# Moving weight roundings, a copy and the steps of the layer borders in a hand-ordered eight-layer kernel

## The diff under test

Six kinds of places are rewritten; PE's products, their number and the transfers stay as they are.

1. Borders: a root of one column whose result isn't used stands ahead of the first squares on ACT; `spread(0)` comes before the second tile's squares of x, those of the third before the last tile's; on DVE `split(0)` comes before `normed(1)`.
2. GLA: the copy `lowT` comes before two roundings and four modulation steps on DVE.
3. SGU: ACT rounds up to two chunks short of `ahead(b)` before each evacuation and the last two behind it; DVE rounds two fewer before V1's statistics, and the rounding before the operand splits moves behind the fourth. The first four operands go to `sgu0d`, a region over space that is free by then, instead of `hT_hi` and `hT_lo`.
4. FOX: four roundings leave the place before the first softmax unit and go into units 9, 17, 25 and 33. The out-projection waits for operands chunk by chunk and takes tiles 0 and 1 first; the modulation's sums use other banks.
5. ATT: two roundings move from before the evacuation of v to the first units.
6. DN: four roundings move from before the evacuation of mk and mv (ACT) and the gate's end (DVE) to the first four levels of head 0.

```diff
@@ trans_act
             act_feed(f + 1)
+            a.activation(stat[:, 63:64], eps[:], ACT.Sqrt)
             squares(0)
             xsquares(0)
             squares(1)
+            spread(0)
             xsquares(1)
-            spread(0)
             squares(2)
             spread(1)
+            xsquares(2)
             squares(3)
-            xsquares(2)
             act_feed(f + 2)
@@ trans_dve
             post(1)
+            split(0)
             normed(1)
-            split(0)
             post(2)
@@ gla_layer, dve
                 dve_paced(i + 1, V0.last + 1, 0, 20, 3)
+                v.wait_ge(small.mm, 2 * j + 1)
+                v.tensor_copy(r.lowT[:], PS[0:GRANK, 1, :]).then_inc(q.lowTd, 1)
                 dve_feed(ahead(Q))
                 dve_mod(i + 1, 20, 24)
-                v.wait_ge(small.mm, 2 * j + 1)
-                v.tensor_copy(r.lowT[:], PS[0:GRANK, 1, :]).then_inc(q.lowTd, 1)
@@ sgu_layer
+            dead = region(f"sgu{j}d", hi=([P, 4, S], F32R), lo=([P, 4, S], F32R))
+            q.operand = lambda k: (dead.hi[:, k, :], dead.lo[:, k, :]) if k < 4 else (hT_hi[:, k, :], hT_lo[:, k, :])
@@ sgu_layer, act
                 for n, b in enumerate(wb):
-                    act_feed(ahead(b))
+                    act_feed(ahead(b) - 2)
                     a.wait_ge(w_used, b.last + 1)
...
                         a.activation(r.zt[:], src, ACT.Silu).then_inc(ps_evac, 1)
+                    act_feed(ahead(b))
                     if b is V1:
@@ sgu_layer, dve
-                dve_feed(ahead(V1))
+                dve_feed(ahead(V1) - 2)
                 v.wait_ge(ps_evac, V1.ev)
...
                 dve_paced(i + 1, ahead(Z1) - 3, 41, 47, 2)
                 dve_mod(i + 1, 47, 48)
-                dve_feed(ahead(Z1))
-                v.wait_ge(w_used, Z1.last + 1)
                 v.wait_ge(q.us, 1)
                 v.wait_ge(q.gated, KT)
                 for k in range(KT):
-                    u = r.usT[:, k, :]
+                    u, (hi, lo) = r.usT[:, k, :], q.operand(k)
                     if k >= 4:
                         if k == 4:
+                            dve_feed(ahead(Z1))
+                            v.wait_ge(w_used, Z1.last + 1)
                             v.wait_ge(ps_evac, Z1.ev)
                         then_dve(v.tensor_tensor(u, u, r.zt[:, k - 4, :], ALU.mult))
-                    then_dve(v.tensor_copy(hT_hi[:, k, :], u))
-                    v.tensor_tensor(hT_lo[:, k, :], u, hT_hi[:, k, :].bitcast(F32), ALU.subtract).then_inc(q.os, 1)
-                    if k == 3:
+                    then_dve(v.tensor_copy(hi, u))
+                    v.tensor_tensor(lo, u, hi.bitcast(F32), ALU.subtract).then_inc(q.os, 1)
+                    if k == 5:
                         dve_modfin(i + 1, (0, 1, 2))
@@ fox_layer
-            q.a_hi, q.a_lo, q.out_ready = hT_hi, hT_lo, None
+            q.a_hi, q.a_lo, q.out_ready = hT_hi, hT_lo, lambda c: (q.os, os_at + CK * c + CK)
+            q.tiles, q.rest, q.mod_bank = ((0, 1), (2, 3)), (q.os, os_at + KT), 4
@@ fox_layer, pe
                 def finish():
-                    pe_mod(i + 1, (0, 1, 2))
+                    t_.wait_ge(q.os, os_at + KT)
+                    pe_mod(i + 1, (4, 5, 7))
...
-                t_.wait_ge(q.os, os_at + KT)
@@ fox_layer, dve
-                dve_feed(ahead(wb[-1]))
...
                     if u >= 1:
                         scale(u - 1)
+                    if u in (9, 17, 25, 33):
+                        dve_feed(wb[-1].last + 2 + u // 8 - 1)
@@ att_layer
-            FEED_AT = {1: kv.first + 1, 16: kv.first + 2, 17: kv.first + 3, 18: qm.first, 19: qm.first + 1, 27: qm.first + 2,
+            FEED_AT = {0: kv.first - 1, 1: kv.first, 2: kv.first + 1, 16: kv.first + 2, 17: kv.first + 3, 18: qm.first, 19: qm.first + 1, 27: qm.first + 2,
@@ att_layer, act
                 def block_done(b):
-                    act_feed(ahead(b))
+                    act_feed(ahead(b) - (2 if b is v0 else 0))
                     a.wait_ge(w_used, b.last + 1)
@@ att_layer, dve
-                for b in wb[1:4]:
-                    dve_feed(ahead(b))
+                dve_feed(ahead(v0) - 2)
@@ dn_layer, act
-                act_feed(ahead(kv))
                 a.wait_ge(w_used, kv.last + 1)
...
+                        if h == 0 and lv <= TT:
+                            act_feed(kv.last + 1 + lv)
@@ dn_layer, dve
-                dve_feed(ahead(kv))
                 v.wait_ge(lens.root, 2)
...
                         if h < NH:
                             level_dve(h, lv)
+                        if h == 0 and lv <= TT:
+                            dve_feed(kv.last + 1 + lv)
```

More of the change, by code:

```diff
@@ L1791, in dve @@
                 dve_feed(ob.first + NS - 1)
-                dve_modfin(i + 1, (0, 1, 2))
+                dve_modfin(i + 1, (4, 5, 7))
             return Group(q=q, load=load, pe=pe, act=act, pool=pool, dve=dve)
```

## What the kernel has to compute

```
first_block, i = 0..3:                       # gated linear attention, spatial gating, forgetting attention, gla again
    shift, scale, gate = split(silu(c) @ w_mod[i] + b_mod[i], 3)
    h = rms_norm(x, norm_pre_g[i]) * (1 + scale) + shift
    o = mixer(h)                             # GLA0, SGU, FOX, GLA1
    x = x + gate * rms_norm(o, norm_post_g[i])
second block, twice:                         # banded attention (ATT), then delta rule (DN), both with memory attention
    x = x + rms_norm(mixer(rms_norm(x, g_pre), mem), g_post)
    x = x + rms_norm(ffn(rms_norm(x, h_pre)), h_post)      # FFN0 after ATT, FFN1 after DN

sgu_mixer:  u, v, z = split(h @ w_in, 3);  u = gelu(u);  v = layer_norm(gelu(v))
            return (u * (w_causal @ v + b_s) * silu(z)) @ w_out
```

## Where the time went without the edit

| | us |
|---|---|
| median of 3 runs | 2621.15 |
| range of the runs | 2619.12 to 2624.45 |
| the profiled execution | 2616.78 |
| its span on the core | 2614.8 |

### Its profile

The page is one execution under the profiler, slowest core; times in us unless marked ns, Lnnn a source line. Parts: engine busy times, 40 slices in busy tenths (PEclk is TensorE's granted clock), DMA queues, the critical chain, the costliest instruction groups (busy, mean ns, idle before and its releaser), DMA issues.

```text
span 2614.8 us, 32587 instructions
## 1 busy us (share of the span) xinstructions
PE 2468.4 (94%) x12787; PEld 2001.7 (77%) x12787; DVE 1390.6 (53%) x2380; ACT 1056.6 (40%) x1994; POOL 264.1 (10%) x420
## 2 busy tenths in 40 slices
PE   6998999999988999999989999999998999999998
PEld 4677778778645778788768888888876888888887
DVE  3587676554475666653255333325866884533322
ACT  4455442342554546453454222215245652422212
POOL 3243021011000023100000000001001110000000
PEclk9999999999989999999989999999997999999999
DMA  6522375346311322142112333233321001333322
GB/s 240 187 83 78 104 250 168 96 159 194 97 45 40 119 93 65 48 135 73 44 39 73 109 97 97 93 98 105 97 92 39 21 5 33 97 97 97 97 97 73
DMA packets 152624, 253.29 MB, mean 97 GB/s; under 512 B 15663, under 2 KB 72314, under 8 KB 151449
## 3 DMA queue, kind: packets, MB, share of 16 engines
q1 hardware_dynamic: 135408, 201.25, 24.4%
q0 software_dynamic: 14816, 48.31, 5.5%
q10 hardware_dynamic: 2249, 1.65, 0.2%
HBM read 248.99 MB, written 5.32 MB: 97 GB/s over the span
## 4 chain that ended last, share of the span: by engine, by line
PE 75%; DVE 11%; ACT 8%; DMA 3%; issue 3%; SPq 0%; DVEq 0%; ACTq 0%
PE PS L220 21%; PE PS L222 20%; PE PS L221 20%; ACT tmp L757 1%; PE PS L996 1%; DVE x L813 1%; DMA mraw<-in_w_mod 1%; DMA hT_a<-in_w_mod 1%; PE PS L2443 1%; DVE w_lo L212 1%; PE PS L2448 1%; PE PS L1652 1%; PE PS L1851 1%; DVE gla_E L1234 1%; PE PS L1639 1%
## 5 line engine op out<-in xcount | busy, mean ns | idle before, releaser
L212 DVE TENSOR_TENSOR w_lo<-w_raw,w_hi 128x1024 fp32r<-128x1024 f32 (+1 forms) x344 | 412.2, 1207 | 697.0 <-ACT w_hi L205 695.9
L205 ACT ACTIVATE w_hi<-w_raw 128x1024 fp32r<-128x1024 f32 (+1 forms) x344 | 356.2, 1045 | 929.5 <-DMA w_raw<-in_ffn_w_gate_up 304.5
L220 PE MATMUL PS<-hT_hi,w_hi 128*128 128x512 f32 (+1 forms) x1728 | 659.2, 381 | 21.6 <-DVE hT_lo L825 12.2
L221 PE MATMUL PS<-hT_lo,w_hi 128*128 128x512 f32 (+1 forms) x1728 | 650.8, 377 | 0.0
L222 PE MATMUL PS<-hT_hi,w_lo 128*128 128x512 f32 (+1 forms) x1728 | 650.7, 377 | 0.0
L220 PEld LDWEIGHTS PS<-hT_hi,w_hi 128*128 128x128 f32 x1728 | 329.6, 191 | 87.0 <-issue 19.8
L222 PEld LDWEIGHTS PS<-hT_hi,w_lo 128*128 128x128 f32 x1728 | 329.7, 191 | 58.9
L221 PEld LDWEIGHTS PS<-hT_lo,w_hi 128*128 128x128 f32 x1728 | 329.9, 191 | 55.7 <-issue 0.2
L220 PE MATMUL PS<-w_hi,hT_hi 128*128 128x512 f32 (+1 forms) x640 | 257.9, 403 | 24.6 <-DVE hT_lo L825 10.4
L222 PE MATMUL PS<-w_hi,hT_lo 128*128 128x512 f32 (+1 forms) x640 | 249.6, 390 | 0.0
L221 PE MATMUL PS<-w_lo,hT_hi 128*128 128x512 f32 (+1 forms) x640 | 249.6, 390 | 0.0
(11 more groups left out here) (628 smaller groups left out, 3334.0 us busy)
## 6 DMA issues: line engine op xcount, KB each, us to landing
w_raw<-in_ffn_w_gate_up SPq DMA_DIRECT2D x176, 256.0 KB, 3.1
mraw<-in_w_mod POOLq DMA_DIRECT2D x160, 256.0 KB, 4.0
w_raw<-in_gla_w_in SPq DMA_DIRECT2D x48, 512.0 KB, 4.7
w_raw<-in_ffn_w_down SPq DMA_DIRECT2D x44, 512.0 KB, 3.7
w_raw<-in_fox_w_in SPq DMA_DIRECT2D x32, 512.0 KB, 3.9
w_raw<-in_sgu_w_in SPq DMA_DIRECT2D x24, 512.0 KB, 4.9
w_raw<-in_dn_w_in SPq DMA_DIRECT2D x24, 512.0 KB, 3.6
w_raw<-in_gla_w_out SPq DMA_DIRECT2D x16, 512.0 KB, 4.6
```

What stands on the lines that cost most here:

```text
L205: nc.scalar.activation(w_hi[:, n % NS, :, 0:m], w_raw[:, n % NS, :, 0:m], ACT.Copy).then_inc(w_hidone, 1)
L212: nc.vector.tensor_tensor(w_lo[:, n % NS, :, 0:m], w_raw[:, n % NS, :, 0:m], w_hi[:, n % NS, :, 0:m].bitcast(F32), ALU.subtract).then_inc( ...
L220: nc.tensor.matmul(o, l_hi, r_hi, start=start, stop=False)
L221: nc.tensor.matmul(o, l_hi, r_lo, start=False, stop=False)
```

## A guess before measuring

PE, busy 94% of the span, was taken as the bound, losing time only to waits and half clock. Terms 14.8 + 6.4 - 4.3 + 3.0 + 3.5 + 1.4 = 24.8 us gave 2592.0, offset to 2596; range 2583 to 2611.

## Measured

Faster: a run takes 0.79% less time than it did.

| | median, us | range of the runs | beside it, before | ratio, 95% interval |
|---|---|---|---|---|
| changed kernel | 2598.51 (5 runs) | 2593.59 to 2603.30 | 2619.12 | 0.9921 [0.9899, 0.9944] |
| the same program, on another chip | 2594.91 (4 runs) | 2592.11 to 2598.51 | 2618.13 | 0.9910 [0.9897, 0.9923] |

The account below looks back on a forecast made before the run.

Parts of the forecast that it names:

- Borders, 14.8: Seven layer borders: 2.0 us gained at each of three token borders, 2.5 at three by halves, 1.3 at the seventh.
- -1.28 us at the head of the chain: Layer borders: a dummy root lets the square root's table load run while PE still computes the last tile.
- the clock stays low: Rival, chance 0.20: waits shorten but half-clock stretches stay at halves borders, lowT, ATT and DN; 13.3 us less gain, 2609.
- the slower case: Rival, chance 0.05: second transposes wait for all of spread(0) and split(0), seven borders lose 19.6 us; 2631.
- The drain: Rival, chance 0.03: about 1.4 us of drain added to each table load, six borders give 8 us more; 2588.
- lowT, 6.4: First gated layer: moving the copy ahead gains 3.9 us of PE's 4.74-us wait plus 2.5 of clock.
- SGU, -4.3: SGU: 1.6 us gained at the first u and z parts, 5.9 lost at the last z part.
- E + 8.8: SGU's last z border: operand splits done 8.8 us after E, the end of PE's last z matmul.
- FOX, 3.0: FOX: net 0.4 us from moving four roundings into units, 2.6 at the out-projection's start, 0.6 of it clock.
- 0.7 each: FOX's softmax units: each of four moved roundings costs 0.7 us, 2.8 in all, bounds 0 and 4.6.
- ATT, 3.5: ATT: two roundings moved behind the first units remove the 2.5-us att_nd wait, most clock loss returns; range 1.5 to 4.2.
- DN, 1.4: DN: 1.9 us at the evacuations plus 2.5 of clock, less 3.0 for four roundings in the first head's levels.

Follow-up runs that it names:

- the borders alone: Kernel before with only the border part of the change (dummy root, spread(0), split(0) and xsquares(2) earlier): 2595.03 us, ratio 0.9913.
- the root alone: Kernel before with only the dummy square root ahead of the first squares, no other border step moved: 2613.72 us, ratio 0.9994.
- the first profile: Profiled execution of the changed kernel in the result table's first row, nothing further changed: 2603.13 us.
- The experiment with one more rounding: Changed kernel with one more rounding (chunk 27) ahead of SGU's last z evacuation: 2582.72 us, ratio 0.9864 to the kernel before.
- all but the borders: Changed kernel with the borders' order as before and without the dummy root: 2617.22 us, ratio 0.9987 to the kernel before.

## Looking back

### Why the prediction was right, and where it wasn't

The forecast was 2596 in 2583 to 2611; the runs gave 2598.5 and 2594.9. The time came out right, but not the shares: the borders brought 23 us where I had 14.8, and the rest 3 where I had 10. That the two errors cancel was luck: most of both is clock that no term held.

- **Borders, 14.8.** The size was near right at the borders themselves: 2.7 at a token border where I had 2.0, 2.2 at one by halves, clock included, where I had 2.5, and 1.5 at the seventh where I had 1.3, 16.1 in all. The 7 us more that the borders alone brought lie elsewhere, in stretches at half clock that became shorter. The reason was wrong in part. I began with "-1.28 us at the head of the chain"; the root alone brings at most 4.5 us in the whole run, leaves the w_lo waits as they were, and is worth 1 us beside the order. The order is the gain: the spread and split of the first tile no longer stand behind the second tile's squares and norm. The case "the clock stays low" didn't come at these borders: behind 1.60 and 0.92 us the clock is 1.00. Nor did the slower case: the second transposes wait 0.4 us, at one border, near the 0.5 that I took.
- **The drain.** The Trainium skill adds a drain to each table load ("ScalarE: Activation LUTs", "What ACT_TABLE_LOAD costs"). The trace before shows none, 0.02 us on either side of the load. The root alone can't tell load from drain: it gained at most 4.5 us, less than the 7.7 of the six loads by themselves, so most of their time wasn't on PE's path.
- **lowT, 6.4.** Right in mechanism, a little large: the wait is 0.8 and 6.1 us are gained there at once, but in the first profile the clock falls to half at 102 us in the same projection, and 4.5 stay. Undoing it costs 5.7 by the step, some 7 by the medians.
- **SGU, -4.3.** Right in mechanism and size: the steps are -1.07, -0.88 and +5.98, the wait 8.93 where I had E + 8.8. The experiment with one more rounding shows the cause.
- **FOX, 3.0.** Net right: beside the kernel before 4.3 ahead of the units, 3.9 lost in them and 3.6 at the end, of which 1.6 is clock that the borders alone bring back too. The term "0.7 each" for a rounding in a unit was 0.5 once and 1.1 three times; the bound of 4.6 held. Four units further it is 0.2 to 0.35, so it was the place, right behind the gate's steps, and not DVE's share of busy time.
- **ATT, 3.5.** Right: 4.1, clock included, inside the 1.5 to 4.2.
- **DN, 1.4.** Wrong by 3: the front gave 2.3 where I had 1.9 and 2.5 of clock, and the levels took 4.0 where I had "a third", 3.0. ACT's rounding, not DVE's, ends the wait at two of the levels (two more waits for hT_b, 1.0 us each).
- **What no term held.** A stretch at half clock in GLA1's projection, 2 us, that neither the profile before nor that of the borders alone has, and those in DN's heads, some 9 us in one execution and absent in another. They are part of why the profiled execution gained 13.7 us and the median 20.6. I added 4.4 us because the profiled execution before stood that far under its median; that of the changed kernel stood 4.6 above its own. Such an offset belongs to single executions, so the term stood for nothing in the change and was luck in its sign.

### What to carry to other kernels

When a rounding is moved behind an evacuation on one engine, look for the engine that waits for it in order: here DVE stood 9 us at a weight that PE didn't need yet, with operands behind it that PE did. A chain over tiles is shortened where the last tile waits, so put a tile's finishing steps ahead of the next tile's first ones before hiding a fixed cost at the head. What filler work costs goes by its place: the same rounding of 1.22 us on DVE cost PE 1.1 us one unit behind a gate's steps and 0.2 to 0.35 four units further on.

### What the runs showed of the hardware that I hadn't expected

The same program with nearly the same waits had DN's heads at a clock of 0.63 over 8.5 us in one execution and at 1.00 in another, 9.4 us apart in all. Executions of one kernel spread over 2.5 to 14 us, the slower mostly at the lower mean clock (all but the borders: 2608.4 at 0.981, 2621.5 at 0.976), so effects of 5 us were told by the steps within traces and hardly by medians.
